# An adaLN product on four 32-column strips of the PE array

### Which function is being tuned?

```python
silu_c = jax.nn.silu(c)            # (1, 1024)
silu_cc = jax.nn.silu(c_ctx)       # (1024,)
h, hc = x, ctx
for i in range(DEPTH):             # 2 layers: retention, then convolution
    mod = (silu_c @ mod_w[i] + mod_b[i])[:, None, :]          # mod_w[i]: (1024, 6144)
    sh_m, sc_m, g_m, sh_f, sc_f, g_f = jnp.split(mod, 6, -1)
    if kind == 0 or ctx_after:
        mod_c = silu_cc @ mod_w[i] + mod_b[i]
        ...
        uc = modulate(rms_norm(hc, norms[i, 0]), csh_m, csc_m)
    u = modulate(rms_norm(h, norms[i, 0]), sh_m, sc_m)
    ...                                                        # token mixer
    h = h + g_m * rms_norm(y, norms[i, 1])
    u = modulate(rms_norm(h, norms[i, 2]), sh_f, sc_f)
    h = h + g_f * rms_norm(moe_ffn(u, *moe_args), norms[i, 3])
```

### Which lines change?

Four matmuls, each on its own strip of 32 columns of the PE array (`tile_position=(0, 32 * g)`), take two k-tiles each and write their partial rows to PSUM partitions 0, 32, 64 and 96. Each matmul now has 32 stationary columns, of which the first one or two are wanted. The copies out of PSUM take all 128 partitions, four stores take the four partial rows to DRAM, one or two loads bring them back side by side, and VectorE adds them with three more operations before the bias. The panels, their order and their buffers stay.

```diff
-                self.rows = view(at + 2 * P, conds * P).rearrange("p (r n) -> p r n", r=conds)[0:blocks]
-                self.blocks, self.conds, self.products = blocks, conds, products[0:conds, 0:blocks * P]
+                self.parts = view(at + 2 * P, 4 * conds * P).rearrange("p (g r n) -> p g r n", g=4, r=conds)[0:blocks]
+                self.rows = self.parts[:, 0]
+                self.blocks, self.conds, self.products = blocks, conds, products[:, 0:blocks * P]
...
-            sp.wait_ge(s_mraw, 16)
+            sp.wait_ge(s_mraw, 64)
             mod_panel(8)
-            sp.wait_ge(s_mback, 16)
+            sp.wait_ge(s_mback, 32)
...
-                pool.dma_start(mod_raw[layer, 0:b.conds, cols], b.products).then_inc(s_mraw, 16)
-                pool.wait_ge(s_mraw, 16 * (part + 1))
-                pool.dma_start(b.rows, mod_raw[layer, 0:b.conds, cols].rearrange("c (b n) -> b c n", n=P)).then_inc(s_mback, 16)
+                for g in range(4):
+                    pool.dma_start(mod_raw[layer, g, 0:b.conds, cols], b.products[32 * g:32 * g + b.conds, :]).then_inc(s_mraw, 16)
+                pool.wait_ge(s_mraw, 64 * (part + 1))
+                for cond in range(b.conds):
+                    pool.dma_start(b.parts[:, :, cond, :], mod_raw[layer, :, cond, cols].rearrange("g (b n) -> b g n", n=P)).then_inc(s_mback, 16)
...
+            act.wait_ge(s_czero, 1)
             act.activation(c_act.rearrange("p t r -> p r t"), c_raw, ACT.Silu).then_inc(s_cact, 1)
...
-                    act.activation(mod_part[2].products[:, n * W:(n + 1) * W], ps[0:1, 5 + n % 3, :], ACT.Copy).then_inc(s_mcp, 1)
+                    act.activation(mod_part[2].products[:, n * W:(n + 1) * W], ps[:, 5 + n % 3, :], ACT.Copy).then_inc(s_mcp, 1)
...
-            def mod_product(w, loaded, count, conds, out):
+            def mod_product(w, loaded, count, out):
 
                 after(pe, loaded, count)
-                for t in range(KT):
-                    last = pe.matmul(out[0:conds, :], c_act[:, t, 0:conds], w[:, t, :], start=(t == 0), stop=(t == KT - 1))
+                for step in range(KT // 4):
+                    for g in range(4):
+                        t = g * (KT // 4) + step
+                        last = pe.matmul(out[32 * g:32 * g + 32, :], c_wide[:, 2 * t:2 * t + 32], w[:, t, :], start=(step == 0), stop=(step == KT // 4 - 1),
+                                         tile_position=(0, 32 * g))
                 last.then_inc(s_mps, 1)
...
-                dve.wait_ge(s_mback, 16 * (part + 1))
+                dve.wait_ge(s_mback, 16 * sum(x.conds for x in mod_part[0:part + 1]))
+                for g in (1, 2):
+                    st.done(dve.tensor_tensor(b.parts[:, g], b.parts[:, g], b.parts[:, g + 1 if g == 2 else 0], ADD))
+                dve.wait_ge(s_dve, st.n)
+                st.then(dve.tensor_tensor(b.rows, b.parts[:, 1], b.parts[:, 2], ADD))
                 st.then(dve.tensor_tensor(b.rows, b.rows, b.bias.unsqueeze(1).to_broadcast([b.blocks, b.conds, P]), ADD))
...
+            dve.memset(c_wide, 0.0).then_inc(s_czero, 1)
             mod_copy(0, range(6))
```

More of the change, by code:

```diff
@@ L162, in sb @@
             return stack.enter_context(nc.sbuf_tensor(name, [P, cols], dt))
-        mod_raw = nc.dram_tensor("mod_raw", [2, 2, MODW], F32, kind="Internal").ap()
+        mod_raw = nc.dram_tensor("mod_raw", [2, 4, 2, MODW], F32, kind="Internal").ap()
         mod_rows = nc.dram_tensor("mod_rows", [2, 2, MODW], F32, kind="Internal").ap()
@@ L177, in build @@
         ring = [ring_all[:, s * KT * W:(s + 1) * KT * W] for s in range(4)]
-        col = sb("col", 160)
-        arena_cols = 18700
+        col = sb("col", 208)
+        arena_cols = 18720
         arena = sb("arena", arena_cols)
@@ L201, in build @@
         c_raw = col[:, 96:112].rearrange("p (r t) -> p r t", r=2)
-        c_act = col[:, 112:128].rearrange("p (t r) -> p t r", r=2)
+        c_wide = col[:, 160:208]
+        c_act = c_wide[:, 0:16].rearrange("p (t r) -> p t r", r=2)
         def view(off, n):
@@ L231, in __init__ @@
                 self.bias, self.norm = view(at, P)[0:blocks], view(at + P, P)[0:blocks]
-                self.rows = view(at + 2 * P, conds * P).rearrange("p (r n) -> p r n", r=conds)[0:blocks]
-                self.blocks, self.conds, self.products = blocks, conds, products[0:conds, 0:blocks * P]
-        mod_part = [ModBuffers(12800, 24, 2, ring[3]), ModBuffers(13312, 24, 1, view(4096, 3072)),
+                self.parts = view(at + 2 * P, 4 * conds * P).rearrange("p (g r n) -> p g r n", g=4, r=conds)[0:blocks]
+                self.rows = self.parts[:, 0]
+                self.blocks, self.conds, self.products = blocks, conds, products[:, 0:blocks * P]
+        mod_part = [ModBuffers(12800, 24, 2, ring[3]), ModBuffers(14080, 24, 1, view(4096, 3072)),
                     ModBuffers(5312, 16, 1, view(0, 2048)),
@@ L324, in build @@
         s_const, s_c, s_x, s_ctx, s_decay = (sem(n) for n in ("const_in", "c_in", "x_in", "ctx_in", "decay_in"))
-        s_cact = sem("c_silu")
+        s_cact, s_czero = sem("c_silu"), sem("c_zeros")
         s_mw = [sem(f"mod_panel_in{s}") for s in range(3)]
@@ L803, in mod_copy3 @@
                 act.wait_ge(s_mps, 20 + n + 1)
-                act.activation(mod_part[3].products[:, n * W:(n + 1) * W], ps[0:1, 6 + n % 2, :], ACT.Copy).then_inc(s_mcp, 1)
+                act.activation(mod_part[3].products[:, n * W:(n + 1) * W], ps[:, 6 + n % 2, :], ACT.Copy).then_inc(s_mcp, 1)
             for cc in range(KT):
@@ L855, in _ @@
                     pe.wait_ge(s_mcp, n - 2)
-                mod_product(panel[n % 3], s_mw[n % 3], n // 3 * 16 + 16, 2 if n < 6 else 1, ps[:, 7 if n == 9 else 4 + n % 3, :])
+                mod_product(panel[n % 3], s_mw[n % 3], n // 3 * 16 + 16, ps[:, 7 if n == 9 else 4 + n % 3, :])
             pe.wait_ge(s_const, 16)
@@ L863, in last_panel @@
                 pe.wait_ge(s_mcp, n - 2)
-                mod_product(panel[n % 3], s_mw[n % 3], n // 3 * 16 + 16, 1, ps[:, 4 + n % 3, :])
+                mod_product(panel[n % 3], s_mw[n % 3], n // 3 * 16 + 16, ps[:, 4 + n % 3, :])
             for j in range(NT):
@@ L952, in mod_product2 @@
                 def mod_product2(n):
-                    mod_product(half_panel[n % 5], s_mwh[n % 5], n // 5 * 16 + 16, 1, ps[:, 5 + n // 2 % 3, n % 2 * F:(n % 2 + 1) * F])
+                    mod_product(half_panel[n % 5], s_mwh[n % 5], n // 5 * 16 + 16, ps[:, 5 + n // 2 % 3, n % 2 * F:(n % 2 + 1) * F])
                 pe.wait_ge(mf.wr, i * 16 + 16)
@@ L1085, in mod_product3 @@
                     pe.wait_ge(s_mcp, 16 + n - 1)
-                mod_product(panel[2 * (n % 2)], s_mw[n % 2], n // 2 * 16 + 80, 1, ps[:, 6 + n % 2, :])
+                mod_product(panel[2 * (n % 2)], s_mw[n % 2], n // 2 * 16 + 80, ps[:, 6 + n % 2, :])
             for cc in range(KT):
@@ L1138, in mod_copy @@
                     dve.wait_ge(s_mps, 6 * part + n + 1)
-                    dve.tensor_copy(b.products[:, n * W:(n + 1) * W], ps[0:b.conds, 7 if (part, n) == (1, 3) else 4 + n % 3, :]).then_inc(s_mcp, 1)
+                    dve.tensor_copy(b.products[:, n * W:(n + 1) * W], ps[:, 7 if (part, n) == (1, 3) else 4 + n % 3, :]).then_inc(s_mcp, 1)
             def mod_finish(part):
@@ L1389, in moe @@
                 if i == 0:
-                    dve.wait_ge(s_mraw, 48)
+                    dve.wait_ge(s_mraw, 192)
                 for j in range(NT):
```

### What does the profiler show before the change?

How to read it: one execution, slowest core, us unless ns; L and a number is a source line. 1 busy time by engine, 2 the same in 40 slices (tenths; PEclk the granted TensorE clock), 3 DMA queues, 4 the chain that set the end, 5 groups by cost and what they waited for, 6 DMA issues and landing times.

```text
span 2956.0 us, 36048 instructions
## 1 busy us (share of the span) xinstructions
PE 2799.9 (95%) x13892; PEld 1881.0 (64%) x13892; DVE 698.4 (24%) x1160; ACT 376.4 (13%) x533; POOL 410.1 (14%) x569
## 2 busy tenths in 40 slices
PE   8899999999999999999999959978999999999995
PEld 1344444444457888888888723225688888888884
DVE  1303030302151111111111149945311111111112
ACT  0201010101101111111111120031011111111111
POOL 0000000000001222222222200000122222222221
PEclk9899999999999999999999969987999999999998
DMA  9510212011327999899999743412499989999896
GB/s 324 207 57 29 71 43 78 28 57 40 140 88 274 343 335 328 301 304 309 312 308 307 259 161 110 175 40 106 165 341 319 321 308 311 318 309 309 309 317 194
DMA packets 145756, 639.70 MB, mean 216 GB/s; under 512 B 18535, under 2 KB 28079, under 8 KB 92720
## 3 DMA queue, kind: packets, MB, share of 16 engines
q1 hardware_dynamic: 112818, 544.77, 50.2%
q0 software_dynamic: 32896, 94.35, 13.1%
HBM read 596.44 MB, written 63.30 MB: 223 GB/s over the span
## 4 chain that ended last, share of the span: by engine, by line
PE 71%; DMA 16%; DVE 7%; issue 3%; ACT 3%; DVEq 0%; POOLq 0%; POOL 0%; ACTq 0%; SPq 0%
PE ps L1045 24%; DMA sum_rows<-arena 13%; PE ps L1057 11%; PE ps L900 6%; PE ps L908 4%; DVE arena L1461 4%; PE ps L938 3%; PE ps L1037 3%; PE ps L849 3%; PE ps L924 3%; PE ps L977 2%; PE ps L1123 2%; PE ps L879 2%; PE ps L885 2%; DMA ring<-in_mod_w 2%
## 5 line engine op out<-in xcount | busy, mean ns | idle before, releaser
L1045 PEld LDWEIGHTS ps<-arena,ring 128*128 128x128 f32 x8576 | 1049.7, 198 | 68.3 <-issue 61.0
L1045 PE MATMUL ps<-arena,ring 128*128 128x80 f32 (+1 forms) x8576 | 1054.0, 282 | 6.1 <-DVE arena L1423 6.1
L1057 PE MATMUL ps<-ring,arena 128*128 128x512 f32 x1072 | 487.3, 597 | 2.6 <-ACT arena L782 2.6
L1430 DVE TENSOR_TENSOR arena<-ps,arena 128x256 f32<-128x256 f32 x134 | 56.9, 424 | 1387.2 <-PE ps L1045 1387.2
L656 POOL DMA_INDIRECT sum_rows<-arena x134 | 200.9, 1499 | 1102.3 <-ACT arena L782 1038.9
L1057 PEld LDWEIGHTS ps<-ring,arena 128*128 128x128 f32 x1072 | 193.8, 191 | 197.3 <-issue 193.0
L782 ACT ACTIVATE arena<-ps,arena 128x1024 f32<-128x1024 f32 x134 | 149.2, 1114 | 1185.8 <-DMA sum_rows<-arena 1019.7
L849 PE MATMUL ps<-ring,col 128*1 128x512 f32 (+2 forms) x448 | 177.2, 556 | 29.3 <-DMA ring<-in_mod_w 28.2
L1423 DVE COPY arena<-ps 128x1024 f32<-128x1024 f32 x136 | 165.2, 1215 | 29.2 <-PE ps L1037 29.2
L646 POOL DMA_INDIRECT arena<-u_rows,arena x138 | 140.5, 1018 | 123.7 <-POOL arena L639 119.0
L1461 DVE SCALAR_TENSOR_TENSOR arena<-arena 128x512 f32<-128x512 f32 (+1 forms) x232 | 154.9, 744 | 0.0
(11 more groups left out here) (216 smaller groups left out, 1584.7 us busy)
## 6 DMA issues: line engine op xcount, KB each, us to landing
ring<-in_moe_w SPq DMA_DIRECT2D x402, 1024.0 KB, 7.2
ring<-in_mod_w SPq DMA_DIRECT2D x20, 2048.0 KB, 11.4
ring<-in_ret_w_in SPq DMA_DIRECT2D x8, 2048.0 KB, 8.8
ring<-in_conv_w SPq DMA_DIRECT2D x6, 2048.0 KB, 15.8
ring<-in_ret_w_in SPq DMA_DIRECT2D x8, 1024.0 KB, 7.8
ring<-in_ret_w_out SPq DMA_DIRECT2D x4, 2048.0 KB, 7.5
ring<-in_mod_w POOLq DMA_DIRECT2D x8, 1024.0 KB, 15.2
ring<-in_shared_w SPq DMA_DIRECT2D x6, 1024.0 KB, 8.3
```

The source lines that it names most:

```text
L1045: last = pe.matmul(ps[:, bank, f * P:f * P + rows], w[:, t, :].rearrange("p (m f) -> p f m", f=FT)[:, f, :], xT[:, s, t, 0:rows], start=(t ...
L1057: last = pe.matmul(ps[:, 5 + half, :], ex_hT[:, s, f, :], w2[:, f, half * W:(half + 1) * W], start=(f == 0), stop=(f == FT - 1))
```

### How fast was the old version?

| | |
|---|---|
| Times, 3 runs | 2949.54, 2955.13, 2959.17 us (median 2955.13) |
| Span of the profiled execution | 2956.0 us; the page gives no other time for it |
| TensorE matmul busy | 2799.9 us, 95% of the span |
| VectorE, ScalarE, GpSimd busy | 698.4, 376.4, 410.1 us |
| Mean granted TensorE clock | 0.969 of full |
| adaLN product (L849) | 448 records, 177.2 us busy, mean of one 556 ns |
| HBM | 639.70 MB moved, mean 216 GB/s |

### What happened to the run time?

Run time went down by 0.69%.

The changed kernel takes 2933.52 us (median of 4 runs, 2932.06 to 2936.16) against 2955.3 us (4 runs), a ratio of 0.9931 with a 95% interval of 0.9917 to 0.9945. That is 21.8 us less, in the range of 2926 to 2950 and 3.5 us under the 2937 forecast. The profiled execution took 2932.6 us, its span is 2930.5 us.

The account below looks back on a forecast made before the run. The prediction took panel loads to limit early products, products to bound the last two panels, and VectorE the convolution. Gains of 2 + 8 + 9 = 19 us, less 1, took about 18 off 2955.1: 2937 us, range 2926 to 2950.

Parts of the forecast that it names:

- 2932 us for strips that overlap fully: Whole kernel: the time predicted if matmuls on different strips overlapped fully, against the forecast of 2937 us.
- The last two panels of the start: Between last turn and first head: 15.75 us standing alone; about 6 us won in order, 10 with perfect overlap, 8 taken.
- 9 record times: Each panel's product: with work started in order, 9 record times instead of 16, so 3.9 us, not 6.9.
- The first ten panels: At the start: perhaps 5 us won before the stores, some 3 us lost to extra stores and additions; 2 us counted.
- the 15.00 us load of the tenth panel: At the start, after the first part's store and load back: this panel load of 15.00 us stays on the chain.
- The half panels ahead of the MoE: Ahead of the first MoE: first six win about 6 us, last two 3 us, routing follows at once; 9 us.
- The convolution: During the convolution: VectorE is busy for 149.56 of 150 us, so the eight panels there win nothing.
- The 1 us against for extra additions: Ahead of the expert loop: VectorE's additions cost 1 us, taken off the 19 us of gains.

### Why was the prediction right, and where it was not?

**The direction and the size were right.** The main cause of the 21.8 us is that four matmuls run at once on the four strips: with all strips taken away and everything else of the change kept, the kernel took 2955.11 us, level with the 2954.53 us of the kernel before, measured beside it. A 2 MB panel takes four waves of 0.43 us of TensorE at full clock, 1.72 us, instead of 6.86. The gain lies in two stages, 16.3 us ahead of the first head and 4.3 us between it and the first expert. The forecast was 2 + 8 + 9 - 1 = 18 us. Its terms were off by 4.2 and 2.0 us one way and by 4.7 the other, and that they nearly cancel is luck. The forecast also named 2932 us for strips that overlap fully, as they did, but that gave only 2 us more at the last two panels, and nothing in it accounts for the other 3.

**The last two panels of the start, forecast 8 us, gave 10.0** (15.75 to 5.71 us). It was right that they stand alone on the path: with these two alone multiplied serially the step took 16.19 us again and the first head started 10.1 us later. The step that failed is the size of a product. The prediction assumed that matmuls start in program order, that the two records of a float32 matmul block each other's strip, and that a panel therefore takes 9 record times of 0.43 us; that gives 6 us here, a full overlap 10, and the 8 lay between. The records in fact start in fours, a wave every 0.43 us at full clock, and four waves make a panel. With the order turned to strip by strip, for which that assumption gives 13 record times a panel, the step took 5.67 us, unchanged. The likeliest reading is that TensorE starts records of free strips ahead of earlier ones whose strip is taken; the traces do not name a record's strip, so this is inferred and not shown. The Trainium skill (TensorE: Matmul & The Clock Gate, Part 3, Measured speedup vs the span model) gives 2.38 times for three column tiles with 512 moving columns; the trace agrees in kind and shows the overlap fuller, with 4.0 times for four strips of float32. The same page of the Trainium skill (Part 3, The mechanism) has matmuls start strictly in program order; with one record at a time on a strip that gives the 13 record times in the strip-by-strip order, the trace has four, and the measurement decides.

**The first ten panels, forecast 2 us, gave 6.2** (the last two start at 101.26 us instead of 107.45; with the ten alone serial they started at 108.99). The term was mis-sized and its path was wrong. The first six panels form the first part, whose rows are stored and read back together; its last product ended 8.7 us sooner, not 5. The forecast had taken the 339 GB/s of the kernel before as what limits the panels, but its products had set that rate: from 11 to 30 us the changed kernel moved 396 GB/s, the kernel before 338. The stores and loads back took 5.5 us more, not 3. But from there on the chain ran through the stored rows and their broadcast, which shrank by a further 1.2 us, and no longer through the 15.00 us load of the tenth panel, which had been said to stay. That panel's product, 9.70 us before and 3.64 now, had kept the turns of the context waiting until 91.5 us, and now ends before the first of them is ready. That gives 8.7 - 5.5 + 1.2 + 1.8 = 6.2 us: the 1.2 are what is left up to VectorE's first modulation (84.34 us before, 79.96 now), the 1.8 what is left from there to the last two panels.

**The half panels ahead of the MoE, forecast 9 us, gave 4.3.** The products' own share came close: 4.0 us on the first six, whose waits for loads were foreseen, and 3.8 on the two behind, 7.8 in all. What was not foreseen is the price of a TensorE that waits. Before, the six products ran without a gap at a mean clock of 0.91, and the clock was full over the turn and the logits behind; now the products take 1.9 us each with gaps of 1.1 to 2.2 us, the granted clock is 0.50, and it is still 0.50 over the turn and the logits, which take 6.7 us instead of 4.2. The shared expert's product behind loses 1.0 us more (23.03 against 22.03), with 4.5 us of it at half clock instead of 2.4. That is 7.8 - 2.5 - 1.0 = 4.3 us. With spare matmuls in the gaps, the strips kept, the clock was 0.90 and full behind, the turn took 1.06 us instead of 1.97, the logits 2.00 instead of 3.67, the last two half panels 1.93 instead of 3.21, and the stage 3.3 us less in one execution; so it is the gaps, and not the strips. The Trainium skill (TensorE: Matmul & The Clock Gate, HAM oscillation) describes matmuls that take less time than the loads they wait for, and a TensorE that comes back to each group of them at half clock. The trace agrees in the outcome, a clock of 0.50 over all six products, though its waits of 1.1 to 2.2 us are mostly shorter than the 1.9 us products and not longer.

**The convolution, forecast 0, gave 0.** VectorE's taps bound it, and it took 410.8 us against 411.2, though TensorE had a fifth less to do there: 98.1 busy us instead of 123.1 in the same 125 us of the work (from 1757.5 us in the changed kernel, which runs 22.5 us ahead there, from 1780 before), at clock 0.90 instead of 1.00, while VectorE was busy 124.59 us in both.

**The 1 us against for extra additions** is not to be seen apart. All the extra stores, loads and additions together, with the overlap taken out, cost 0.85 us at the start and nothing that the times resolve.

What stays open is how TensorE decides which record starts, since the trace does not say on which strip a record ran. Each stage also rests on one traced execution of each kernel.

### What carries over to other kernels?

Matmuls with at most 32 stationary columns can be spread over column strips, in float32 too, and here the order in which they were issued made no difference. Count the gain only where the product is what the chain waits for: here 103 busy us were saved and 21 arrived, the rest being waits for panels or time under VectorE. And where a faster product leaves TensorE waiting in small gaps, price what comes next at half clock. Spare matmuls kept the clock up here; whether they shorten the kernel is not shown by one run.

### What did the runs show of the hardware that was not expected?

- With float32 matmuls on four strips, records start four at a time, within 20 ns of each other (50 ns when issued strip by strip), although each matmul leaves two records; waves of four follow at 0.43 us at full clock and 0.85 us at half. A panel of 16 records is four waves in both orders of issue.
- With gaps of 1.1 to 2.2 us between products of 1.9 us, the granted clock stayed at half over 18.5 us, 11.2 of them busy. At the start of the changed kernel it was full from 20.0 to 23.45 us (stretch 20.04:23.45 at 1.00) and half behind (23.45:30.00 at 0.50), although the waits ahead of the second and third product had been 1.8 and 2.0 us. A product at half clock on strips (1.94 us) took nearly twice one at full (1.07 us).
- When the clock comes back differs between executions of nearly the same code, and moved one stage by up to 3.6 us: with the first ten panels serial, and also strip by strip, the logits took 2.00 us, in the changed kernel 3.67.
- A serial product with 128 stationary columns takes as long as one with 1: 22.70 us for the six half panels with all panels serial, 22.87 before, both behind a wait of 13.7 us for their first load.
